# PEER gate products and diagonals made on GpSimd in place of VectorE, between the gathers of a 1-core Trainium2 decoder trunk

## The chip, the cores and the metric

One core of a Trainium2 (trn2) chip runs the whole program as one launch. The metric is the device time of one launch in microseconds (us); lower is better. The engines are named as in the profile: PE (TensorE), DVE (VectorE), ACT (ScalarE), POOL (GpSimd) and SP (SyncE).

## What is computed

A decoder trunk of two layers over 512 tokens of width 1024, in float32. Layer 0 mixes with HGRN2 and S5, layer 1 with a gated DeltaNet; each mixer is followed by a PEER expert layer, and the trunk ends with an RMSNorm. The change is in the PEER layer. Per token and head (8 heads) it selects 16 of 16384 experts, so 128 experts a token, each a row of `u_tab` and a row of `v_tab`:

```python
def block(args):
    xb, eb, gb = args
    act = jax.nn.gelu(jnp.einsum('td,tkd->tk', xb, u_tab[eb]).astype(jnp.float32), approximate=False)
    return jnp.einsum('tk,tkd->td', (gb * act).astype(xb.dtype), v_tab[eb])
```

## The kernel before, in words

**Tiles and rounds.** A tile is 128 tokens; two layers of 4 tiles give 8 tiles. A tile takes 8 rounds, and a round 16 gathers, so there are 64 rounds (`ROUNDS`) and 1024 gathers. A gather (L646) is an indirect DMA on GpSimd's queue: for each of 128 partitions it fetches one expert's row, 1024 numbers of `u` and 1024 of `v` side by side, 8 KB a partition. The 128 partitions of a gather are 64 tokens with two experts each. Rows go into a ring of 8 slots (`NS`), and from gather 736 on (`LONG_FROM`, round 46) of 15 (`NS_LONG`), since the seven further slots lie over buffers of the mixers.

**What one pair of rows goes through.** VectorE multiplies the `u` half of each row with the token and sums it (`dot`, L2172, the custom instruction of 128x1024). ScalarE takes the gelu of two dots at a time (`gelus`, L1408), so two gathers make a pair, and there are 512 pairs. VectorE multiplies gelu and gate into a pair of diagonal matrices `wdiag` (`weights`, L2183, two instructions of 128x64; `place` is the 0/1 pattern of a diagonal; four pairs of buffers, `PAIRS`). TensorE multiplies the diagonals with the `v` halves and adds up in PSUM (`values`, L756, 8 matrix multiplications of 128x512 a pair) and counts `v_free` up by two, which frees both slots: the gather that comes 8 (later 15) gathers on waits for it.

**What sets the order.** Every engine has a program written out in order, with semaphores between the engines. In each round VectorE, TensorE and ScalarE go through 16 slots of time; the pairs' work stands at fixed slots, and everything else (the mixers, the routing of the next rounds with `route`, `ids_across`, `gates`, query and score matrices) is dealt out between by numbers of slots (`Paced`). VectorE makes the diagonals of a pair just before the dot that follows the pair. ScalarE's gelu, TensorE's values and VectorE's diagonals each wait in their engine's order. GpSimd has nothing but gathers in the loop: the first of a round waits for the round's expert numbers (`ids_ready`), which VectorE writes after the tenth dot of the round before, and gather 736 waits for `xn_ready` 4, the last normalised input of the second PEER layer, after which the mixers' buffers are free.

**Mixers beside it.** The gathers of the first layer's PEER run beside the second half of layer 0's mixer and then beside the DeltaNet; by the trace this is so from 240 to 720, from 960 to 1480 and from 1760 to 2240 us. Between these and after 2240 us there is little beside the experts.

Of the kernel before, what the change touches and what calls it, by code (L numbers as in the profile page):

```python
# [17 lines left out]
ALU = mybir.AluOpType  # L18
# [3 lines left out]
P = 128  # L22
# [11 lines left out]
TOPK = 16  # L34
# [8 lines left out]
NS = 8  # L43
NS_LONG = 15
PAIRS = 4
HEADS = PH * TT
GT = 2 * P
ROUNDS = 2 * HEADS
# [122 lines left out]
LONG_FROM = 46 * TOPK  # L171


def slot_of(at):

    return at % NS if at < LONG_FROM else (at - LONG_FROM) % NS_LONG
# [4 lines left out]
for _i in range(ROUNDS * TOPK):  # L181
    _held = _uses.setdefault(slot_of(_i), [])
    SLOT_BEFORE[_i] = _held[-1] if _held else None
    SLOT_USE[_i] = len(_held) + 1
    _held.append(_i)


def rows_at(t, i):
# [92 lines left out]
def trunk(nc, xT, wall, glu_w, s5_b, s5_bt, s5_c, small, uv_tab, out):  # L281
    ctx = ExitStack()
    with ctx:
# [176 lines left out]
        wdiag = scr[:, 0, :].rearrange("p (b j c) -> p b j c", b=PAIRS, j=2)  # L460
# [7 lines left out]
        swap, place = sel[:, 0:P], sel[:, P:P + 64]  # L468
# [36 lines left out]
        gate = [rcol(352 + 16 * i, TOPK) for i in range(2)]  # L505
        gate_hi = rcol(448, 8)
        dots = [rcol(384 + 16 * i, TOPK) for i in range(2)]
        gelu = [rcol(416 + 16 * i, TOPK) for i in range(2)]
# [104 lines left out]
        @block.gpsimd  # L613
        def _(pool):
            own = Chain(pool, s["pool_own"])
            pool.memset(ident[:, :], 0.0)
            pool.memset(mean_d[:, :], 1.0 / D)
            pool.memset(mean_h[:, :], 1.0 / P)
            pool.memset(maskc[:, :], 1.0)
            own.link(pool.memset(ones[:, :], 1.0))  # L620
            pool.affine_select(out=ident[:, :], in_=ident[:, :], compare_op=ALU.not_equal, fill=1.0, base=0,
                               pattern=[[-1, P]], channel_multiplier=1)

            pool.affine_select(out=maskc[:, :], in_=maskc[:, :], compare_op=ALU.is_ge, fill=0.0, base=0,
                               pattern=[[1, P]], channel_multiplier=-1)
            pool.iota(iota16[:, :], [[1, TOPK]], base=0, channel_multiplier=0,
                      allow_small_or_imprecise_dtypes=True)
            row = scr[:, 0, 0:P].bitcast(I32)
            col = scr[:, 0, P:2 * P].bitcast(I32)
            pool.iota(row, [[0, P]], base=0, channel_multiplier=1)  # L630
            pool.iota(col, [[1, P]], base=0, channel_multiplier=0).then_inc(s["const_pool"], 1)
            pool.memset(lanes0, 0.0).then_inc(s["const_pool"], 1)


            def gather(g, k):

                at = g * TOPK + k
                if k == 0:
                    pool.wait_ge(s["ids_ready"], g + 1)
                    if g == 0:  # L640
                        pool.wait_ge(s["first_mm"], 4)
                if at == LONG_FROM:
                    pool.wait_ge(s["xn_ready"], 4)
                if SLOT_BEFORE[at] is not None:
                    pool.wait_ge(s["v_free"], SLOT_BEFORE[at] // 2 * 2 + 2)
                pool.indirect_dma_start(  # L646
                    out=whole_row(at), out_offset=None, in_=uv_tab,
                    in_offset=bass.IndirectOffsetOnAxis(ap=ids[g % 2][:, k:k + 1], axis=0)
                ).then_inc(arrived[slot_of(at)], 16)

            for r in range(ROUNDS):
                if r == 14:
                    row = zT[:, 0, 0:P].bitcast(I32)
                    col = zT[:, 0, P:2 * P].bitcast(I32)
                    pool.wait_ge(s["xn_ready"], 2)
                    pool.iota(row, [[0, P]], base=0, channel_multiplier=1)
                    pool.iota(col, [[1, P]], base=0, channel_multiplier=0).then_inc(s["const_pool"], 1)
                for k in range(TOPK):
                    gather(r, k)

# [1096 lines left out]
        def _(dve):  # L1759
            own = Chain(dve, s["dve_own"])  # L1760
# [3 lines left out]
            stt = dve.scalar_tensor_tensor  # L1764
# [299 lines left out]
            def route(g):  # L2064
# [62 lines left out]
                for at, _, dst, _ in both:  # L2127
                    m = dve.tensor_reduce(dst, at, AX.X, ALU.add)
# [43 lines left out]
                dve.tensor_tensor_reduce(u, u, xrep[:, k % 2, :], 1.0, 0.0, ALU.mult, ALU.add,  # L2172
                                         dots[g % 2][:, k:k + 1]).then_inc(s["dot_done"], 1)

            def weights(g, b):

                dve.wait_ge(s["gelu_ready"], 8 * g + b + 1)
                if b == 0:
                    dve.wait_ge(s["gate_found"], 2 * g + 2)
                if 8 * g + b >= PAIRS:  # L2180
                    dve.wait_ge(s["v_free"], 2 * (8 * g + b - PAIRS) + 2)
                for n in (2 * b, 2 * b + 1):
                    m = stt(wdiag[:, b % PAIRS, n % 2, :], place, gelu[g % 2][:, n:n + 1],  # L2183
                            gate[g % 2][:, n:n + 1].to_broadcast([P, 64]), ALU.mult, ALU.mult)
                m.then_inc(s["w_ready"], 1)

            def tile_done(t):

                yield 6
# [192 lines left out]
                next(nxt)  # L2382
            for r in range(ROUNDS + 1):
                for k in range(TOPK):
                    if r and k == 0:
                        weights(r - 1, 7)
                    if r < ROUNDS and k >= 2 and k % 2 == 0:
                        weights(r, k // 2 - 1)
                    if r < ROUNDS:
                        dot(r, k)  # L2390
                    if r == 0 and k == 0:
# [89 lines left out]
```

## Time and profile before

| what | us |
|---|---|
| median of 3 runs | 3191.61 (3190.18 to 3192.74) |
| profiled execution, its own time | 3205.82 |
| its span, first to last instruction | 3204.1 |
| busy: PE / DVE / ACT / POOL | 2522.7 / 2462.9 / 999.5 / 1177.8 |
| DMA: bytes, mean rate | 1185 MB, 370 GB/s |

Busy times and all rows below are of the profiled execution; durations in a group are means. A matrix multiplication's end is modelled by the profile, and spans on POOL are rough. A wait is put down to the engine whose signal came last. The DMA share is the mean busy share of 16 DMA engines.

### The profile page before, as it was taken

The numbers are of one execution on the slowest core, as the hardware profiler recorded it, in microseconds if no ns is written. First come the engines' busy times: TensorE is split into PE (matmuls) and PEld (weight loads), VectorE is DVE, ScalarE is ACT, GpSimd is POOL, SyncE is SP. The second block draws the span as 40 slices with busy tenths as digits, with TensorE's granted clock in tenths as the row PEclk, the third lists the DMA queues.
The fourth block names the chain that finished last, engine by engine and source line by source line (L and its number), as shares of the span: only waits on it lengthen the run. The fifth ranks groups of instructions, "written<-read, shape, count | busy, mean of one in ns | idle before, by whom it ended". The sixth has DMA issues, their size and how long they took to land.

```text
span 3204.1 us, 35672 instructions
## 1 busy us (share of the span) xinstructions
PE 2522.7 (79%) x11976; PEld 1414.4 (44%) x11976; DVE 2462.9 (77%) x7332; ACT 999.5 (31%) x1868; POOL 1177.8 (37%) x1041
## 2 busy tenths in 40 slices
PE   7879898686679889878877988988786767755665
PEld 6776554342236455545533656645442323221111
DVE  8647999778787778867677667888977677868874
ACT  3523333311114454462221445455321211121111
POOL 0003444344443333434343333333434344435442
PEclk8889998898879999999988999999997887788677
DMA  5129999999999999979999999999999999999996
GB/s 210 65 106 400 410 412 384 373 389 419 419 417 384 382 376 375 383 276 389 418 419 409 346 352 364 388 384 347 420 418 389 394 420 419 420 420 389 420 420 269
DMA packets 182393, 1185.08 MB, mean 370 GB/s; under 512 B 19648, under 2 KB 25792, under 8 KB 50880
## 3 DMA queue, kind: packets, MB, share of 16 engines
q0 software_dynamic: 147456, 1073.81, 82.7%
q1 hardware_dynamic: 34752, 108.98, 8.9%
q8 instruction: 95, 1.56, 0.2%
q14 instruction: 90, 0.74, 0.1%
HBM read 1180.61 MB, written 2.10 MB: 369 GB/s over the span
## 4 chain that ended last, share of the span: by engine, by line
PE 38%; DMA 26%; DVE 17%; ACT 7%; issue 7%; POOL 4%; another core or an unknown queue 1%; ACTq 0%; DVEq 0%; SPq 0%; POOLq 0%
DMA arena<-uv_tab,cols 26%; PE ps L756 13%; PE xps L689 7%; DVE arena L2172 6%; PE ps L689 4%; POOL arena L646 4%; DVE scr L2183 2%; ACT L1408 2%; PE xps L1114 1%; PE ps L728 1%; DVE arena L2267 1%; PE xps L1165 1%; PE xps L1188 1%; PE xps L1185 1%; DVE cols L2075 1%
## 5 line engine op out<-in xcount | busy, mean ns | idle before, releaser
L646 POOL DMA_INDIRECT arena<-uv_tab,cols x1024 | 1173.7, 1146 | 1970.2 <-PE ps L756 1306.3
L756 PE MATMUL ps<-arena,scr 128*64 128x512 f32 x4096 | 1211.4, 721 | 503.9 <-DVE scr L2183 478.5
L2172 DVE CUSTOM_DVE_ANT_0 arena<-arena 128x1024 f32<-128x1024 f32 x1024 | 1249.6, 1221 | 322.8 <-DMA arena<-uv_tab,cols 262.8
L756 PEld LDWEIGHTS ps<-arena,scr 128*64 128x64 f32 x4096 | 283.2, 154 | 1131.3 <-DVE scr L2183 660.0
L1408 ACT ACTIVATE cols<-cols 128x2 f32<-128x2 f32 x512 | 104.2, 203 | 1430.9 <-DVE cols L2172 1348.9
L2183 DVE SCALAR_TENSOR_TENSOR scr<-sel,cols 128x64 f32<-128x64 f32 x1024 | 243.6, 279 | 248.0 <-ACT cols L1408 230.3
L689 PE MATMUL xps<-arena,wring 128*128 128x256 f32 x1600 | 383.3, 387 | 6.0 <-ACT arena L1609 4.6
L689 PEld LDWEIGHTS xps<-arena,wring 128*128 128x128 f32 x1600 | 294.5, 191 | 94.0 <-issue 48.4
L689 PE MATMUL ps<-arena,wring 128*128 128x256 f32 x1152 | 274.4, 393 | 4.8 <-DVE arena L1785 4.1
L689 PEld LDWEIGHTS ps<-arena,wring 128*128 128x128 f32 x1152 | 221.2, 196 | 80.4 <-issue 45.6
L1408 ACT ACT_TABLE_LOAD x153 | 196.3, 1283 | 2.8
L2172 DVE DVE_READ_ACCUMULATOR2_ANT cols<- 128x1 f32 x1024 | 83.7, 82 | 0.0
L1165 PEld LDWEIGHTS xps<-arena 128*128 128x128 f32 x448 | 55.8, 195 | 50.6 <-DVE arena L2280 24.6
L1165 PE MATMUL xps<-arena 128*128 128x128 f32 x448 | 65.5, 290 | 15.4 <-DVE arena L2280 9.3
L1403 ACT ACT_TABLE_LOAD x56 | 71.8, 1283 | 1.0
L728 PE MATMUL ps<-ident,arena 128*64 128x128 f32 x512 | 41.7, 315 | 36.4 <-ACT arena L1397 36.0
L2075 DVE FIND_INDEX8 cols<-cols,arena 128x8 uint32<-128x128 f32 x256 | 69.8, 284 | 0.0
L2070 DVE MAX8 cols<-arena 128x8 f32<-128x128 f32 x256 | 61.6, 282 | 5.8 <-ACT arena L1537 5.5
L2267 DVE SCALAR_TENSOR_TENSOR arena<-arena,consts 128x256 f32<-128x256 f32 x144 | 63.1, 479 | 2.2 <-ACT arena L1596 1.6
L1114 PE MATMUL xps<-arena 128*128 128x256 f32 x256 | 63.2, 398 | 0.0
L728 PEld LDWEIGHTS ps<-ident,arena 128*64 128x64 f32 x512 | 34.3, 160 | 55.7 <-ACT arena L1397 47.2
L1785 DVE SCALAR_TENSOR_TENSOR arena<-h,consts,rt 128x256 f32<-128x256 f32 (+1 forms) x104 | 37.9, 416 | 25.9 <-ACT rt L1433 16.4
(445 smaller groups left out, 2822.7 us busy)
## 6 DMA issues: line engine op xcount, KB each, us to landing
wring<-wall SPq DMA_DIRECT2D x176, 512.0 KB
arena<-uv_tab,cols POOLq DMA_INDIRECT x1024
arena<-wall SPq DMA_DIRECT2D x16, 512.0 KB, 8.6
h<-xT SPq DMA_DIRECT2D x2, 1024.0 KB, 10.7
arena<-glu_w SPq DMA_DIRECT2D x2, 1024.0 KB
out<-arena SPq DMA_DIRECT2D x4, 512.0 KB
arena<-s_b SPq DMA_DIRECT2D x1, 512.0 KB, 9.3
arena<-s_bt SPq DMA_DIRECT2D x1, 512.0 KB, 9.9
```

What stands on the lines that cost most here:

```text
L646: pool.indirect_dma_start(out=whole_row(at), out_offset=None, in_=uv_tab, in_offset=bass.IndirectOffsetOnAxis(ap=ids[g % 2][:, k:k + 1], a ...
L689: mm = pe.matmul(o, wring[:, n % NSLOT, k, :], rhs[k], start=(first and k == 0), stop=(k == DC - 1), skip_group_check=True)
L728: mm = pe.matmul(side[64 * e:64 * e + 64, tl(k)], xn[:, 4 * (i % 2) + k, at:at + 64], ident[:, :], start=True, stop=True, skip_group_check ...
L756: mm = pe.matmul(ps[4 + half][64 * j:64 * j + 64, :], wdiag[:, b % PAIRS, j, :], pair_row(at + j, 1)[:, T * half:T * half + T], start=(g % ...
L1114: mm = pe.matmul(o, z_w[c][:, k, :], hm[:, k, :], start=(k == 0), stop=(k == DC - 1), skip_group_check=True)
L1165: mm = pe.matmul(ps[2][:, tl(j)], negA[:, tl(j)], inv[:, tl(j)], start=(j == 0), stop=(j == 3), skip_group_check=True)
L1403: act.activation(soft_e, sel_v, ACT.Exp, bias=soft_m, accum_out=soft_s).then_inc(s["soft_exp"], 1)
L1408: act.activation(gelu[g % 2][:, 2 * b:2 * b + 2], dots[g % 2][:, 2 * b:2 * b + 2], ACT.Gelu).then_inc(s["gelu_ready"], 1)
L2075: m = dve.max_index(top_i[:, c, lo:lo + 8], top_v[:, c, lo:lo + 8], keyed[:, c, :])
L2172: dve.tensor_tensor_reduce(u, u, xrep[:, k % 2, :], 1.0, 0.0, ALU.mult, ALU.add, dots[g % 2][:, k:k + 1]).then_inc(s["dot_done"], 1)
L2183: m = stt(wdiag[:, b % PAIRS, n % 2, :], place, gelu[g % 2][:, n:n + 1], gate[g % 2][:, n:n + 1].to_broadcast([P, 64]), ALU.mult, ALU.mult)
L2267: mm = stt(o, raw_in(i)[:, e, j:j + GT], conv_w[:, GH * i + 2 * p + e, j:j + 1], o, ALU.mult, ALU.add)
```

## The change

VectorE's `weights` is dropped with both of its calls. GpSimd gets `diagonals`, with the same waits: it multiplies two columns of the gelu tile with the gates in place (128x2), waits for that to be complete, and writes both diagonals of the pair in one product of 128x128. `DIAG_AT` puts the diagonals of pair p just ahead of gather 2p+7 in GpSimd's order; those of the last pairs stand behind the last gather. The wait for `xn_ready` moves from gather 736 to gather 744, the first one that writes to a slot over the mixers' buffers.

```diff
+DIAG_AT = {}
+for _p in range(ROUNDS * TOPK // 2):
+    DIAG_AT.setdefault(min(2 * _p + NS - 1, ROUNDS * TOPK), []).append(_p)
...
+            def diagonals(g, b):
+
+                two = slice(2 * b, 2 * b + 2)
+                pool.wait_ge(s["gelu_ready"], 8 * g + b + 1)
+                if b == 0:
+                    pool.wait_ge(s["gate_found"], 2 * g + 2)
+                if 8 * g + b >= PAIRS:
+                    pool.wait_ge(s["v_free"], 2 * (8 * g + b - PAIRS) + 2)
+                own.link(pool.tensor_tensor(gelu[g % 2][:, two], gelu[g % 2][:, two], gate[g % 2][:, two], ALU.mult))
+                pool.tensor_tensor(wdiag[:, b % PAIRS, :, :], place.unsqueeze(1).to_broadcast([P, 2, 64]),
+                                   gelu[g % 2][:, two].unsqueeze(2).to_broadcast([P, 2, 64]),
+                                   ALU.mult).then_inc(s["w_ready"], 1)
...
-                if at == LONG_FROM:
+                if at == LONG_FROM + NS:
                     pool.wait_ge(s["xn_ready"], 4)
+                for p in DIAG_AT.get(at, ()):
+                    diagonals(p // 8, p % 8)
...
+            for p in DIAG_AT[ROUNDS * TOPK]:
+                diagonals(p // 8, p % 8)
...
-            def weights(g, b):
...
-                for n in (2 * b, 2 * b + 1):
-                    m = stt(wdiag[:, b % PAIRS, n % 2, :], place, gelu[g % 2][:, n:n + 1],
-                            gate[g % 2][:, n:n + 1].to_broadcast([P, 64]), ALU.mult, ALU.mult)
-                m.then_inc(s["w_ready"], 1)
...
-                    if r and k == 0:
-                        weights(r - 1, 7)
-                    if r < ROUNDS and k >= 2 and k % 2 == 0:
-                        weights(r, k // 2 - 1)
```

The order of the instructions shows what stands behind what. On GpSimd, rounds 45 to 47 before (one row is a run of like gathers; `x15` is their count):

```order
L646 DMA arena<-uv_tab,cols 128x2048 [waits v_free,ids_ready]
L646 DMA arena<-uv_tab,cols 128x2048 [waits v_free] x15
L646 DMA arena<-uv_tab,cols 128x2048 [waits v_free,xn_ready,ids_ready]
L646 DMA arena<-uv_tab,cols 128x2048 [waits v_free] x7
L646 DMA arena<-uv_tab,cols 128x2048 x7
L646 DMA arena<-uv_tab,cols 128x2048 [waits v_free]
L646 DMA arena<-uv_tab,cols 128x2048 [waits v_free,ids_ready]
```

In the changed kernel, GpSimd around gathers 736 to 748 (L648 is the product of gelu and gate, L649 the one that writes the diagonals):

```order
L666 DMA arena<-uv_tab,cols 128x2048 [waits v_free]
L666 DMA arena<-uv_tab,cols 128x2048 [waits v_free,ids_ready]
L648 TENSOR_TENSOR cols<-cols 128x2 [waits v_free,gelu_ready]
L649 TENSOR_TENSOR scr<-sel,cols 128x128 [waits pool_own]
L666 DMA arena<-uv_tab,cols 128x2048 [waits v_free] x2
...
L648 TENSOR_TENSOR cols<-cols 128x2 [waits v_free,gate_found,gelu_ready]
L649 TENSOR_TENSOR scr<-sel,cols 128x128 [waits pool_own]
L666 DMA arena<-uv_tab,cols 128x2048 [waits v_free]
L666 DMA arena<-uv_tab,cols 128x2048 [waits xn_ready]
L648 TENSOR_TENSOR cols<-cols 128x2 [waits v_free,gelu_ready]
L649 TENSOR_TENSOR scr<-sel,cols 128x128 [waits pool_own]
```

Two products stand between every second gather and the next, so a gather now also stands behind the gelu of a pair, and a pair's diagonals behind the slot waits of earlier gathers; the wait for `xn_ready` has moved by eight gathers.

On VectorE, a piece of a DeltaNet round before (L2172 the dot with its accumulator read, L2183 the diagonals, L2280 a masked update of the DeltaNet, the others routing):

```order
L2280 COPY_PREDICATED arena<-arena 128x512 [waits negA_ready]
L2070 MAX cols<-arena 128x8 [waits dve_own]
L2070 MAX cols<-arena 128x8
L2183 SCALAR_TENSOR_TENSOR scr<-sel,cols 128x64 [waits v_free,gelu_ready]
L2183 SCALAR_TENSOR_TENSOR scr<-sel,cols 128x64
L2172 ISA arena,cols<-arena 128x1024 [waits arrived6]
L2172 ISA cols 128x1
```

The same piece in the changed kernel (line numbers are 10 to 22 higher):

```order
L2290 COPY_PREDICATED arena<-arena 128x512 [waits negA_ready]
L2092 MAX cols<-arena 128x8 [waits dve_own]
L2092 MAX cols<-arena 128x8
L2194 ISA arena,cols<-arena 128x1024 [waits arrived6]
L2194 ISA cols 128x1
```

The two instructions and their wait for the gelu are gone, and VectorE goes from the routing straight to the next dot. The orders of TensorE, ScalarE and SyncE are the same in both kernels.

## Rows read from the trace of the kernel before

**Rows 1.** Page, costliest groups: line, engine, operation, tiles, count | busy us, mean ns | idle before
```profile
L646 POOL DMA_INDIRECT arena<-uv_tab,cols x1024 | 1173.7, 1146 | 1970.2 <-PE ps L756 1306.3
L756 PE MATMUL ps<-arena,scr 128*64 128x512 f32 x4096 | 1211.4, 721 | 503.9 <-DVE scr L2183 478.5
...
L2183 DVE SCALAR_TENSOR_TENSOR scr<-sel,cols 128x64 f32<-128x64 f32 x1024 | 243.6, 279 | 248.0 <-ACT cols L1408 230.3
```

**Rows 2.** Busy time by stretch: length, PE, PEld, DVE, ACT, POOL (counts), PEclk, DMA share, GB/s
```profile
240.00:720.00 480.00, 415.55 (x2038) 245.03 (x2036) 399.24 (x1246) 145.29 (x258) 192.72 (x162) 0.93 0.98 394
720.00:960.00 240.00, 167.72 (x584) 67.25 (x584) 189.89 (x577) 37.54 (x85) 100.43 (x91) 0.81 1.01 419
960.00:1480.00 520.00, 443.07 (x2350) 277.83 (x2352) 406.17 (x1170) 247.88 (x464) 197.74 (x167) 0.93 0.93 366
1760.00:2240.00 480.00, 433.81 (x2270) 280.61 (x2268) 365.69 (x1045) 244.63 (x425) 168.77 (x149) 0.97 0.93 364
2400.00:2440.00 40.00, 29.44 (x98) 12.50 (x100) 30.62 (x94) 8.71 (x17) 18.59 (x18) 0.74 0.88 358
2560.00:2860.00 300.00, 203.89 (x716) 77.19 (x716) 234.37 (x693) 38.97 (x98) 132.57 (x121) 0.80 1.01 420
```

**Rows 3.** DVE's waits in 240:720, 960:1480, 1760:2240: total us, times, longest
```profile
DVE scr L2183 <- ACT cols L1408: 34.7, 21, 4.8
...
DVE scr L2183 <- ACT cols L1408: 77.8, 31, 8.7
...
DVE scr L2183 <- ACT cols L1408: 67.8, 34, 7.1
```

**Rows 4.** PE's waits in the same three stretches, in that order
```profile
PE ps L756 <- DVE scr L2183: 52.0, 24, 8.8
...
PE ps L756 <- DVE scr L2183: 46.1, 22, 4.9
...
PE ps L756 <- DVE scr L2183: 18.1, 13, 3.9
```

**Rows 5.** Groups of instructions on POOL, shapes kept apart
```profile
L632 POOL MEMSET arena<- 128x2064 f32 x1 | 1.8, 1808 | 0.0
...
L621 POOL TENSOR_SCALAR_AFFINE_SELECT ident<-ident 128x128 f32<-128x128 f32 x1 | 0.3, 287 | 0.2 <-POOL ones L620 0.2
...
L626 POOL IOTA iota<- 128x16 f32 x1 | 0.1, 145 | 0.0
```

**Rows 6.** Timeline, POOL, a gather and an iota behind it: start us, us
```profile
864.84 0.95 POOL L646 DMA_INDIRECT arena<-uv_tab,cols  x1 [0.30 <-issue]
...
865.81 0.25 POOL L656 IOTA arena<- 128x128 int32 x1
```

**Rows 7.** Timeline, one pair in a DMA-fed stretch
```profile
808.44 0.94 POOL L646 DMA_INDIRECT arena<-uv_tab,cols  x1 [2.29 <-PE ps L756]
809.13 1.22 DVE L2172 CUSTOM_DVE_ANT_0 arena<-arena 128x1024 f32<-128x1024 f32 x1 [0.74 <-DMA arena<-uv_tab,cols]
809.68 1.48 POOL L646 DMA_INDIRECT arena<-uv_tab,cols  x1 [0.30 <-issue]
...
810.40 0.20 ACT L1408 ACTIVATE cols<-cols 128x2 f32<-128x2 f32 x1 [3.50 <-DVE cols L2172]
...
810.94 0.47 DVE L2183 SCALAR_TENSOR_TENSOR scr<-sel,cols 128x64 f32<-128x64 f32 x2
```

**Rows 8.** Timeline, two pairs in a DeltaNet stretch
```profile
1115.23 1.94 PE L756 MATMUL ps<-arena,scr 128*64 128x512 f32 x8
...
1117.48 1.18 POOL L646 DMA_INDIRECT arena<-uv_tab,cols  x1 [3.31 <-PE ps L756]
...
1119.03 1.94 PE L756 MATMUL ps<-arena,scr 128*64 128x512 f32 x8
```

**Rows 9.** DVE's waits over the whole span: dots that wait for x rows
```profile
DVE arena L2172 <- ACT arena L1397: 47.2, 13, 6.9
```

**Rows 10.** Timeline, POOL: the gather that waits for the last xn
```profile
2422.08 1.58 POOL L646 DMA_INDIRECT arena<-uv_tab,cols  x1 [12.20 <-DVE arena L1785]
```

More of the change, by code:

```diff
@@ L2173, in dot @@
                                          dots[g % 2][:, k:k + 1]).then_inc(s["dot_done"], 1)
-            def weights(g, b):
[L2177 to L2181, printed above, removed]
-                for n in (2 * b, 2 * b + 1):
-                    m = stt(wdiag[:, b % PAIRS, n % 2, :], place, gelu[g % 2][:, n:n + 1],
-                            gate[g % 2][:, n:n + 1].to_broadcast([P, 64]), ALU.mult, ALU.mult)
-                m.then_inc(s["w_ready"], 1)
             def tile_done(t):
```

## The prediction

> **What bounds the kernel now.** I read the page's costliest groups first, then the busy time of the engines by stretch, then who waits for whom in three of these stretches, and last the timeline, where one pair of rows can be followed. In the groups, VectorE's diagonals are 243.6 us of work with 248.0 us of idle time just ahead of them, nearly all (230.3) for ScalarE's gelu [rows 1]. That is 0.48 us of work and 0.45 us of waiting for each of 512 pairs, 0.93 us together, and that is what leaves VectorE. What it is worth is read by stretch [rows 2]. In 720 to 960 us the DMA engines are full (share 1.01, 419 GB/s), and from 2560 us on again (420 GB/s): a gathered row of 128 x 8 KB takes 1.049 MB / 420 GB/s = 2.5 us there, a pair 5.0, and a faster engine gives nothing. In 240 to 720, 960 to 1480 and 1760 to 2240 us (1480 us, the mixers' stretches) the DMA share is 0.98, 0.93 and 0.93 and TensorE is busy 415.6 + 443.1 + 433.8 = 1292 us, 87%; VectorE is busy 1171 us and waits another 34.7 + 77.8 + 67.8 = 180.3 us for gelus in front of diagonals [rows 3], 91% together. So in half of the loop two engines are nearly full, and TensorE is the fuller one once VectorE's gelu wait is gone. TensorE's own idle time there is 188 us, of which 52.0 + 46.1 + 18.1 = 116.2 us are waits for diagonals [rows 4]. No more than these 116 us and a few small waits can come back in the mixers.
>
> **What leaves VectorE (gain).** The two instructions a pair and their wait go. In the DMA-fed stretches nothing comes of it: there VectorE waits for the next row anyway. In the mixers' stretches dots come earlier, and TensorE's 116.2 us shrink where VectorE was late, not where the gelu was: the gelu follows the dot, but stands in ScalarE's own order. The rows don't divide the two; between 0 and 116 I take half, **-58 us**.
>
> **What GpSimd adds, clean.** First product (2 elements a partition): below the 145 ns of the 16-element iota [rows 5], I take 0.13. Its completion wait: the one such link that shows is 0.2 us, in the row of the affine select [rows 5]. Second product (128 elements from two operands): no row has it. From below 0.287 us, the affine select with one operand of that size; from above three times that, 0.86. I take 0.40: the nearest row is the select, and a further operand at the big memset's 1808 ns / 2064 = 0.88 ns an element adds 0.11 [rows 5]. A compute instruction follows a gather after 0.02 us (864.84 + 0.95 to 865.81) [rows 6]. So gelu to diagonals takes 0.02 + 0.13 + 0.2 + 0.40 = 0.75 us; VectorE takes 0.81 (gelu ends 810.60, diagonals 811.41) [rows 7]. Clean, the two are even. The Trainium skill (GPSIMD Engine Reference, section 4.1 on engine selection) speaks against the move: two-input elementwise work is about 2x slower on GpSimd than on VectorE; an estimate by that rule is 2 x 0.47 = 0.94 us in place of 0.53 for the two products, and the sum below, with 0.41 us more on the 59 waits and on a quarter of the 239 pairs counted there, would be some 50 us higher.
>
> **Waiting for VectorE.** The gather that starts at 808.44, ahead of a dot, takes 0.94 us; the one at 809.68, inside the dot of 809.13 to 810.35, takes 1.48 and ends 0.81 after the dot [rows 7]. So a GpSimd instruction that comes during a dot waits for the dot's end; the gathers' mean of 1.146 us is 0.21 above the clean 0.94 [rows 1]. With two dots of 1.22 us in a pair of some 5.5 us (5.3 by the 91 gathers of 720 to 960 us [rows 2], 6.2 in the mixers) a product meets one in 45% of cases and then waits 0.61 on average: 0.27 for the first product, less for the second, which follows it: 0.45 a pair. Where the gelu comes last, diagonals are therefore 0.75 + 0.45 - 0.81 = 0.4 us later than now. TensorE waits for diagonals 24 + 22 + 13 = 59 times in the mixers [rows 4]: **+24 us**.
>
> **The new chain on GpSimd's queue.** In the 8-slot ring gather 2p+8 waits until TensorE has used pair p, and the diagonals of pair p+1 now stand behind that gather. From the end of pair p on TensorE to the start of pair p+1: 0.31 (1117.17 to 1117.48 [rows 8]) + 0.94 + 0.02 + 0.13 + 0.2 + 0.40 = 2.0 us, with 0.21 + 0.45 for dots 2.7. Before, VectorE could make diagonals up to four pairs ahead. The other work on TensorE covers 2.7 us in most pairs; in 1100 to 1140 us one gap in six is shorter, 1117.17 to 1119.03 = 1.86 [rows 8], short by 0.84, 0.14 us a pair. The mixers' stretches hold 162 + 167 + 149 = 478 gathers [rows 2], 239 pairs of 6.2 us each: **+34 us** (ends 0, if earlier dots elsewhere pay for it, and +80 with a second product of 0.86).
>
> **DMA-fed stretches with 8 slots** (720 to 960 us, and at most 680 in all: 240 to 2400 without the mixers' 1480). In [rows 7] the diagonals would come at 811.35 in place of 811.41, but the gather of 809.68 now stands behind them, 2 us later. Every second gather loses some 2 us of its lead out of a ring of 8 x 2.5 = 20 us. The queue stays filled unless a VectorE burst adds to it: **+8 us**; the ends are 0 and the 8% by which the mixers' share of 0.93 is below 1.01, 54 us.
>
> **Long ring and tile starts.** From 2400 us on 15 slots exist, but gather 2p+9 waits for gelu p+1, so GpSimd is at most 7 rows past the last pair that has its gelu. That still covers 17 us of transfers; a dot waits for a new tile's x rows 13 times, 6.9 us at most at a time and several in a row at a tile start [rows 9]. **+8 us** (0 to 47, all of that row). The other way, the gather that waited 12.20 us for the last xn at 2422 [rows 10] no longer does; 2400 to 2440 us ran at 358 GB/s in place of 420 [rows 2], 40 x (1 - 358/420) = **-6 us** (ends -6 and 0).
>
> **Sum:** -58 + 24 + 34 + 8 + 8 - 6 = +10 us on the profiled execution's 3205.8 us. That execution is 14.2 us above the median of 3191.6, so I expect 3202 us by the median. All other orders (TensorE, ScalarE, SyncE) are unchanged.
>
> **Rivals.**
> (a) *The relief wins.* VectorE gets 0.93 us of each 6.2 back in the mixers, and ScalarE there mostly waits for dots, so gelus come earlier too. Three quarters of 116 come back (-87), the new waits cost 24 + 16, the ring terms 8 + 8 - 6: -37 us, 3155. For it: VectorE at 91%. Against: TensorE at 87%. It decides if TensorE's wait for diagonals falls below half of 116 us.
> (b) *GpSimd becomes the bound.* Second product at 0.86 and both products behind whole dots: 2.0 + 0.46 + 0.21 + 1.2 = 3.9 us, with TensorE's 1211.4 / 512 = 2.37 us a pair [rows 1] 6.3 us, against (2400 - 240) / 368 = 5.9 now: +0.4 x 368 = +147, 3339. Against it: the 0.287 row.
> (c) *VectorE waits for GpSimd too.* A dot that comes during a product would wait for its end. No row shows it, since no GpSimd instruction that reads much runs beside dots now. Products of 0.53 us that meet a dot or another two-operand instruction in half of the pairs take back 0.27 of the 0.93 us, a third of the gain: +19, 3221. The Trainium skill (SBUF — State Buffer, "SBUF: two separate sides") has that rule: the port pair that both engines share is an exclusive lock for the whole instruction, either way; the gather behind the dot [rows 7] agrees in the one direction.
> (d) *It changes nothing.* The DMA queue hides both sides: 3192, within 0.2%, 6.4 us, which is about what a measurement of this kernel can tell from no change.
>
> **How the numbers follow.** Forecast 0.37; (a) 0.36; (d) 0.17; (b) 0.05; (c) 0.05. Slower is the forecast with (b) and (c), 0.47; faster 0.36; same 0.17. The two large terms, -58 and +58, are both uncertain by about half, so the range has to reach well into (a): 3148 to 3255 leaves out (b), the far end of (a) and a second product near 0.86. The forecast's own range is 3198 to 3230.
>
> **What would show it.** Right: the second product near 0.4 us with a tail of about 1.2 more; VectorE's wait for gelus gone and its idle time moved in front of dots; TensorE's wait for diagonals in the mixers about as large as now but with GpSimd as releaser; no gap in the gathers at 2410 to 2422; the DMA share in 720 to 960 us at 0.98 or more. Wrong: that share at 0.95 (then the chain of gather, products and TensorE binds), TensorE's wait below 60 us in the mixers (then (a)), or dots longer than 1.22 us (then (c)).

## The result, and the profile after

| what | us |
|---|---|
| changed kernel, median of 4 runs | 3257.51 (3236.63 to 3266.77) |
| before, median of 4 runs | 3191.52 (3190.18 to 3192.74) |
| ratio, with its 95% interval | 1.0197 (1.0178 to 1.0215) |
| profiled execution after, its own time (span) | 3236.63 (3234.9) |

The change costs 66 us, 2%. Slower was forecast as the likeliest sign, but the size was not: the median lies 55 us above the predicted 3202 and 2.5 us above the range's upper end of 3255 (by the ratio of 1.0197 the time is 3254, just within). The profiled execution is the lowest of the four, 30.8 us above the one of before (3205.82). So the trace accounts for some 31 us of the loss, and the other runs lost more than it shows.

The page after, busy time by engine, the chain that ended last, and the costliest groups (line, engine, operation, tiles, count | busy us, mean ns | idle before):

```profile
PE 2501.7 (77%) x11976; PEld 1396.4 (43%) x11976; DVE 2278.0 (70%) x6308; ACT 999.0 (31%) x1868; POOL 1659.0 (51%) x2065
...
PE 51%; DMA 19%; POOL 13%; DVE 6%; ACT 6%; issue 5%; POOLq 0%; ACTq 0%; SPq 0%; DVEq 0%
...
L778 PE MATMUL ps<-arena,scr 128*64 128x512 f32 x4096 | 1209.6, 720 | 613.1 <-POOL scr L649 612.3
L2194 DVE CUSTOM_DVE_ANT_0 arena<-arena 128x1024 f32<-128x1024 f32 x1024 | 1259.2, 1231 | 575.2 <-DMA arena<-uv_tab,cols 503.4
...
L648 POOL TENSOR_TENSOR cols<-cols 128x2 f32<-128x2 f32 x512 | 202.6, 396 | 409.6 <-ACT cols L1430 404.2
...
L649 POOL TENSOR_TENSOR scr<-sel,cols 128x128 f32<-128x128 f32 x512 | 264.0, 516 | 40.1
```

The change does what it says. VectorE's 1024 instructions of L2183 and their wait of 230 us for gelus [rows 1] are gone, and VectorE is busy 2278 us in place of 2463. It did not become faster for that: its idle time went in front of the dots, where it waits 503.4 us for rows that have not landed. Before, it was 262.8:

```profile
L2172 DVE CUSTOM_DVE_ANT_0 arena<-arena 128x1024 f32<-128x1024 f32 x1024 | 1249.6, 1221 | 322.8 <-DMA arena<-uv_tab,cols 262.8
```

TensorE waits 613.1 us ahead of its values, 504 before [rows 1], now for GpSimd. GpSimd, which was 4% of the chain that ended last, is 13% of it.

By stretch (length, then busy us and counts of PE, PEld, DVE, ACT, POOL, then PEclk, DMA share, GB/s), in the order of [rows 2]:

```profile
240.00:720.00 480.00, 406.47 (x2011) 237.50 (x2010) 368.20 (x1071) 145.46 (x257) 273.35 (x320) 0.95 0.98 394
720.00:960.00 240.00, 163.24 (x574) 65.83 (x574) 170.84 (x469) 37.00 (x84) 146.77 (x175) 0.82 1.00 402
960.00:1480.00 520.00, 428.44 (x2284) 264.05 (x2284) 368.98 (x982) 246.15 (x460) 281.69 (x329) 0.94 0.93 360
1760.00:2240.00 480.00, 429.86 (x2300) 279.30 (x2301) 331.58 (x880) 235.97 (x413) 248.06 (x292) 0.97 0.94 360
2400.00:2440.00 40.00, 33.65 (x140) 18.53 (x138) 26.94 (x73) 6.45 (x15) 24.90 (x30) 0.96 1.01 419
2560.00:2860.00 300.00, 204.82 (x756) 83.33 (x756) 210.85 (x579) 45.72 (x106) 164.27 (x232) 0.85 1.01 414
```

The row to read is the second. There the DMA engines were full at 419 GB/s [rows 2], and nothing could be gained or, it seemed, lost; now the rate is 402. The share of busy time, 1.00 beside 1.01, hardly tells it: the rate does. In 2400 to 2440 us, where the last `xn` had held up a gather, the rate rose from 358 to 419. TensorE's granted clock (PEclk, a mean over its two levels) is not behind the loss: it is 0.95, 0.82, 0.94 and 0.97 in the first four stretches, and was 0.93, 0.81, 0.93 and 0.97.

The trace can also be cut by rounds, from the start of one round's first dot to the start of a later one's, and for the last group to the end of the span. The stretches of time move when the kernel gets slower, the rounds do not. Times in us, of the profiled executions; the groups of rounds begin near 230, 662, 970, 1514, 1744, 2257 and 2428 us before:

```
rounds             0-8  9-15  16-26  27-31  32-41  42-45  46-63
before             432   307    545    229    513    172    776
changed            434   320    550    238    514    178    774
mixer beside it    yes    no    yes     no    yes     no     no
```

From the first dot on the kernel got 34 us longer (the first dot comes 3 us earlier). Of these 13 + 9 + 6 = 28 lie in the three groups that were fed by the DMA with 8 slots, and 2 + 5 + 1 = 8 in the mixers' groups, which are half of the loop; the long ring gained 2. With 8 rounds a tile and 4 tiles a layer, rounds 32 and later are the second layer's: from 1760 us on the mixer runs beside the second layer's experts, not the first's.

**One loop, followed in the timeline** (changed kernel; GpSimd, TensorE's values and a query product, one gelu and one dot; start us, us, engine, line):

```profile
811.15 1.94 PE L778 MATMUL ps<-arena,scr 128*64 128x512 f32 x8
...
813.02 3.72 PE L711 MATMUL ps<-arena,wring 128*128 128x256 f32 x16
...
816.67 1.94 PE L778 MATMUL ps<-arena,scr 128*64 128x512 f32 x8
...
817.27 0.20 ACT L1430 ACTIVATE cols<-cols 128x2 f32<-128x2 f32 x1
...
818.91 1.73 POOL L666 DMA_INDIRECT arena<-uv_tab,cols  x1 [2.41 <-PE ps L778]
...
820.67 0.20 POOL L648 TENSOR_TENSOR cols<-cols 128x2 f32<-128x2 f32 x1
820.95 0.40 POOL L649 TENSOR_TENSOR scr<-sel,cols 128x128 f32<-128x128 f32 x1
...
821.40 1.94 PE L778 MATMUL ps<-arena,scr 128*64 128x512 f32 x8 [1.71 <-POOL scr L649]
...
823.65 0.94 POOL L666 DMA_INDIRECT arena<-uv_tab,cols  x1 [1.15 <-PE ps L778]
824.61 0.20 POOL L648 TENSOR_TENSOR cols<-cols 128x2 f32<-128x2 f32 x1
824.86 1.23 DVE L2194 CUSTOM_DVE_ANT_0 arena<-arena 128x1024 f32<-128x1024 f32 x1 [2.09 <-DMA arena<-uv_tab,cols]
824.89 1.45 POOL L649 TENSOR_TENSOR scr<-sel,cols 128x128 f32<-128x128 f32 x1
...
826.40 1.94 PE L778 MATMUL ps<-arena,scr 128*64 128x512 f32 x8 [2.74 <-POOL scr L649]
```

Values of pair p end at 818.61; the gather that waited for the slots they free starts at 818.91; its 1.73 us over, the products of pair p+1 follow, although their gelu had ended at 817.47; TensorE, which waited 1.71 us, starts pair p+1 at 821.40, 4.73 us after pair p. The next turn takes 5.00. A pair of rows takes 5.0 us on the DMA engines, 5.3 with the other transfers between (91 gathers in 240 us before [rows 2]). The turn before took 5.52 (from 811.15), as TensorE was at a query product of 3.72 us when the diagonals came. So in these turns values, gather and products go round in a closed loop that takes about as long as the transfers, and a ring that has lost its lead can hardly get it back. That the queue runs dry shows in the rate of 720 to 960 us in 40 slices of 6 us, first before, then after:

```profile
GB/s 419 423 414 418 421 423 421 415 421 422 419 414 418 425 412 425 416 422 421 421 412 420 420 421 421 419 419 421 410 421 423 421 410 412 416 415 420 420 419 415
```

```profile
GB/s 421 419 418 419 421 421 418 418 422 420 396 377 401 284 356 374 412 416 423 386 395 369 378 414 418 429 418 418 419 421 416 419 421 416 426 377 386 388 295 416
```

Before, no slice is below 410. After, the first ten slices are full too, and from 780 us on there are spells down to 284.

### The profile page after: what moved, and what is told of

Read it like the earlier page. It is cut to its first block, busy times and chain, and to the rows that moved or that the text cites. A ratio compares the mean times of both kernels' runs of the same rounds, so it can differ in the third digit from the quotient of the medians.

```text
span 3234.9 us, 35672 instructions
## 1 busy us (share of the span) xinstructions
PE 2501.7 (77%) x11976; PEld 1396.4 (43%) x11976; DVE 2278.0 (70%) x6308; ACT 999.0 (31%) x1868; POOL 1659.0 (51%) x2065
## 4 chain that ended last, share of the span: by engine, by line
PE 51%; DMA 19%; POOL 13%; DVE 6%; ACT 6%; issue 5%; POOLq 0%; ACTq 0%; SPq 0%; DVEq 0%
PE ps L778 22%; DMA arena<-uv_tab,cols 19%; PE xps L711 9%; POOL arena L666 6%; PE ps L711 6%; POOL scr L649 4%; POOL cols L648 3%; DVE arena L2194 3%; PE xps L1136 2%; PE xps L1210 1%; PE xps L1187 1%; PE xps L1207 1%; PE ps L750 1%; ACT L1430 1%; PE xps L972 1%
## 5 line engine op out<-in xcount | busy, mean ns | idle before, releaser
L666 POOL DMA_INDIRECT arena<-uv_tab,cols x1024 | 1188.2, 1160 | 1103.9 <-PE ps L778 756.8
L778 PE MATMUL ps<-arena,scr 128*64 128x512 f32 x4096 | 1209.6, 720 | 613.1 <-POOL scr L649 612.3
L2194 DVE CUSTOM_DVE_ANT_0 arena<-arena 128x1024 f32<-128x1024 f32 x1024 | 1259.2, 1231 | 575.2 <-DMA arena<-uv_tab,cols 503.4
L648 POOL TENSOR_TENSOR cols<-cols 128x2 f32<-128x2 f32 x512 | 202.6, 396 | 409.6 <-ACT cols L1430 404.2
L649 POOL TENSOR_TENSOR scr<-sel,cols 128x128 f32<-128x128 f32 x512 | 264.0, 516 | 40.1
L2290 DVE COPY_PREDICATED arena<-arena,xps 128x512 f32<-128x512 uint32 x72 | 48.8, 725 | 49.8 <-PE xps L1210 43.9
L2285 DVE SCALAR_TENSOR_TENSOR arena<-arena 128x512 f32<-128x512 f32 x16 | 11.1, 694 | 73.1 <-ACT arena L1631 73.1
```

What stands on the lines that cost most here:

```text
L648: own.link(pool.tensor_tensor(gelu[g % 2][:, two], gelu[g % 2][:, two], gate[g % 2][:, two], ALU.mult))
L649: pool.tensor_tensor(wdiag[:, b % PAIRS, :, :], place.unsqueeze(1).to_broadcast([P, 2, 64]), gelu[g % 2][:, two].unsqueeze(2).to_broadcast ...
L666: pool.indirect_dma_start(out=whole_row(at), out_offset=None, in_=uv_tab, in_offset=bass.IndirectOffsetOnAxis(ap=ids[g % 2][:, k:k + 1], a ...
L778: mm = pe.matmul(ps[4 + half][64 * j:64 * j + 64, :], wdiag[:, b % PAIRS, j, :], pair_row(at + j, 1)[:, T * half:T * half + T], start=(g % ...
```

## The experiments

In the expectations the theories are told with each run. The main one by then: the loss is the chain on GpSimd's queue, a pair's products behind a gather that waits for the pair before. The changed kernel's 3257.51 us stand from the result above; the kernel before was timed anew with each set of runs and is the second number of each comparison.

**1. The wait for `xn`, moved alone** (kernel before):

```diff
-                if at == LONG_FROM:
+                if at == LONG_FROM + NS:
                     pool.wait_ge(s["xn_ready"], 4)
```

> The kernel before with one part of the change alone: the wait for the last normalised input stands ahead of gather 744, not 736; VectorE makes the diagonals as before. Both theories expect the same: the 12.2 us wait at 2422 us goes, 2400 to 2440 us runs near 420 GB/s in place of 358, and the time falls by about 6 us (0 to 10) below the kernel before.

3188.71 against 3192.04, ratio 0.9986 (0.9975 to 0.9998): -3 us. The row of 2400 to 2440 us:

```profile
2400.00:2440.00 40.00, 28.70 (x101) 12.01 (x101) 34.05 (x102) 7.59 (x17) 19.72 (x18) 0.79 1.01 419
```

The rate there is the expected 419. The time shows half of the expected 6 us, at the edge of what can be measured. By rounds, 46 to 63 take 770 us in place of 776, but that is mostly the one execution of before: runs 2 and 6 below, in which the gather still waits 11.5 and 11.3 us for the last `xn`, take 771 and 772 there. So the gap is closed, and by the time it was worth some 3 us (1 to 8 by the interval).

**2. Gathers late as in the change, products on VectorE** (kernel before; every second gather waits for the gelu that the changed kernel's products wait for):

```diff
+                if at % 2 == 1 and at >= NS - 1:
+                    pool.wait_ge(s["gelu_ready"], (at - NS + 1) // 2 + 1)
```

> The kernel before, with GpSimd's waits for the gelus at the places where the change has its diagonals, and nothing else: VectorE still makes the diagonals, GpSimd makes none. Theory 1 (the chain: the diagonals of pair p+1 stand behind gather 2p+8, which waits for TensorE's use of pair p) expects 0 to +12 us against the kernel before, since no diagonals stand behind a slot's wait. Theory 2 (the lead: gathers that wait for a gelu come too late, the queue runs dry) expects most of the change's loss, +30 us or more, with the DMA share in 720 to 960 us at 402 GB/s as in the changed kernel.

3192.81 against 3192.04, ratio 1.0004 (0.9992 to 1.0017). The rate in 720 to 960 us is 415 GB/s, not the 402 that the second theory expects. That a gather stands behind a gelu costs nothing that can be measured, and the theory that the lost lead of the gathers is the loss falls.

**3. The diagonals one gather earlier** (changed kernel):

```diff
-    DIAG_AT.setdefault(min(2 * _p + NS - 1, ROUNDS * TOPK), []).append(_p)
+    DIAG_AT.setdefault(min(2 * _p + NS - 2, ROUNDS * TOPK), []).append(_p)
```

> The changed kernel with the diagonals of a pair one gather earlier on GpSimd's queue: ahead of gather 2p+6, so no longer behind a wait for TensorE's use of the pair before, but the gathers' lead is one row shorter. Theory 1 (the chain) expects it to be faster than the changed kernel by 20 us or more, 3200 to 3235 us, with TensorE's wait for diagonals in 720 to 960 us well under 76 us. Theory 2 (the lead) expects it to be slower than the changed kernel by 10 us or more, with the rate in 720 to 960 us below 402 GB/s.

3188.0 against 3192.04, ratio 0.9985 (0.9973 to 0.9996). One position in GpSimd's order is worth the whole loss of 66 us; of the 4 us below the kernel before, 3 can be run 1's edit, which is part of the change. Pair p+1's products now stand ahead of gather 2p+8, which waits for pair p, and behind gather 2p+7, which waits for pair p-1 only. Who waits for whom in 720 to 960 us (us in total, times, longest), first the changed kernel, then this one:

```profile
POOL arena L666 <- PE ps L778: 80.6, 44, 3.3
PE ps L778 <- POOL scr L649: 76.3, 33, 3.1
DVE arena L2194 <- DMA arena<-uv_tab,cols: 66.3, 65, 4.0
...
POOL cols L648 <- ACT cols L1430: 1.6, 2, 1.0
```

```profile
POOL cols L648 <- ACT cols L1430: 72.6, 38, 3.1
PE ps L778 <- POOL scr L649: 70.9, 30, 4.0
DVE arena L2194 <- DMA arena<-uv_tab,cols: 62.0, 70, 2.0
...
POOL arena L666 <- PE ps L778: 3.1, 5, 0.9
```

In the changed kernel GpSimd's queue stands at gathers that wait for slots (80.6 us), and the products behind them find their gelu ready (1.6 us). Here the products wait for their gelu (72.6 us), which is the data they need, and the gathers find their slot free (3.1). TensorE's own wait did not fall well under 76 us as expected: it is 70.9, and before it was 71.1, so in this stretch it does not tell the kernels apart. The rate does:

```profile
720.00:960.00 240.00, 167.83 (x590) 67.70 (x588) 175.74 (x493) 37.67 (x85) 129.06 (x184) 0.81 1.01 418
```

**4. The ceiling: no products at all** (kernel before):

```diff
-                pe.wait_ge(s["w_ready"], 8 * g + b + 1)
+                pe.wait_ge(s["w_ready"], min(8 * g + b + 1, PAIRS))
+                pe.wait_ge(s["gelu_ready"], 8 * g + b + 1)
...
             def weights(g, b):
+                if 8 * g + b >= PAIRS:
+                    return
```

> The kernel before without products: after the first four pairs nobody writes diagonals, TensorE goes by the gelu alone and uses the old ones (the gates, the gelus and so the sums of later pairs are left out). It shows what VectorE's 0.93 us a pair is worth if the work went nowhere. The prediction's term was -58 us for the relief, plus some 0.5 us a pair that TensorE's wait is shorter: 3110 to 3150 us. If the DMA and TensorE bind anyway, 3180 to 3192 us, and the move had nothing to win.

3138.99 against 3192.04, ratio 0.9829 (0.9813 to 0.9846): -53 us. That is the most that VectorE's 0.93 us a pair can be worth, since TensorE no longer waits for products either. By rounds the mixers' groups give 10 + 24 + 18 = 52 us of the 66 that lie between the two profiled executions (the one of before is 14 us above its median), and the group from round 46 on 9. Two of the mixers' stretches:

```profile
960.00:1480.00 520.00, 462.61 (x2446) 292.24 (x2445) 394.00 (x1052) 256.90 (x483) 202.30 (x177) 0.94 0.95 382
1760.00:2240.00 480.00, 434.34 (x2326) 278.24 (x2326) 354.91 (x939) 246.96 (x441) 182.61 (x158) 0.98 0.96 382
```

Both rates are up by 16 to 18 GB/s from [rows 2].

**5. The products on ScalarE** (kernel before; `weights` leaves VectorE, GpSimd has its gathers alone):

```diff
...
+                for n in (2 * b, 2 * b + 1):
+                    m = act.activation(gelu[g % 2][:, n:n + 1], gelu[g % 2][:, n:n + 1], ACT.Identity,
+                                       scale=gate[g % 2][:, n:n + 1])
+                own.link(m)
+                for n in (2 * b, 2 * b + 1):
+                    m = act.activation(wdiag[:, b % PAIRS, n % 2, :], place, ACT.Identity,
+                                       scale=gelu[g % 2][:, n:n + 1])
+                m.then_inc(s["w_ready"], 1)
...
```

> The kernel before with the gates and diagonals made by ScalarE right behind the pair's gelu (four small instructions); VectorE and GpSimd make none, and no wait for another engine stands between gelu and diagonals but the buffers'. By theory 1 (the chain) the relief of VectorE is worth up to the 53 us that the run without products gave, less ScalarE's added time: four instructions of some 0.2 us a pair in the mixers, where ScalarE's lateness counts. 3145 to 3185 us. If the loss of the change came from losing VectorE as the maker (its place in the order), this would be 3192 us or slower.

3188.69 against 3193.71, ratio 0.9985 (0.9974 to 0.9995): 4 us short of the expected range. The four activations are dearer than assumed (groups, mean ns):

```profile
L1420 ACT ACTIVATE scr<-sel,cols 128x64 f32<-128x64 f32 x1024 | 300.4, 340 | 16.6
...
L1416 ACT ACTIVATE cols<-cols 128x1 f32<-128x1 f32 x1024 | 246.4, 288 | 17.0
```

They put 2 x 288 + 2 x 340 ns = 1.26 us between the gelu and the values. As in run 3, the likely account is that the relief of VectorE is there and a longer way from gelu to TensorE takes it back. With the late `xn` wait of run 1 on top (both diffs together):

> The run with ScalarE's diagonals, with the wait for the last normalised input ahead of gather 744: the two parts that each gave 3 to 5 us add up if they are independent, 3181 to 3187 us; if the ring refills anyway, 3188 us as with ScalarE's diagonals alone.

3187.32 against 3192.34, ratio 0.998 (0.997 to 0.999): the two small gains hardly add up.

**6. Products that nobody waits for** (kernel before, with two products of the same shapes at the change's places in GpSimd's order, from constants into a spare buffer, without the wait for the gelu):

```diff
+                if at % 2 == 1 and at >= NS - 1:
...
+                    own.link(pool.tensor_tensor(spare[:, 0:2], ones[:, 0:2], ones[:, 2:4], ALU.mult))
+                    pool.tensor_tensor(spare[:, P:2 * P].rearrange("p (j c) -> p j c", j=2),
+                                       place.unsqueeze(1).to_broadcast([P, 2, 64]),
+                                       spare[:, 0:2].unsqueeze(2).to_broadcast([P, 2, 64]),
+                                       ALU.mult).then_inc(own.sem, 1)
```

> The kernel before, VectorE making the diagonals, and GpSimd doing two products of the change's shapes at the change's places into a spare buffer, from constants, waiting for nothing and awaited by nobody. Theory 1 (the chain) expects 0 to +8 us against the kernel before. Theory 3 (GpSimd's time and the shared port: products lengthen the gathers' queue and hold up VectorE's two-operand instructions) expects +25 us or more and dots above 1.25 us on average.

3204.86 against 3193.71, ratio 1.004 (1.0024 to 1.0056): +11 us, between the two theories. The dots' group:

```profile
L2181 DVE CUSTOM_DVE_ANT_0 arena<-arena 128x1024 f32<-128x1024 f32 x1024 | 1262.4, 1234 | 304.8 <-DMA arena<-uv_tab,cols 264.8
```

A dot takes 1234 ns in place of 1221 (the changed kernel's 1231), 13 us over all. VectorE does wait for GpSimd's products, but little: all that products at these places cost by being there is a sixth of the 66 us.

**7. The second product made twice** (changed kernel):

```diff
+                own.link(pool.tensor_tensor(wdiag[:, b % PAIRS, :, :], place.unsqueeze(1).to_broadcast([P, 2, 64]),
+                                   gelu[g % 2][:, two].unsqueeze(2).to_broadcast([P, 2, 64]),
+                                   ALU.mult))
```

> The changed kernel with the product that writes the diagonals made twice, one behind the other: 0.48 us more a pair in GpSimd's chain. Theory 1 expects the whole of it on the path in the DMA-fed stretches with 8 slots, some 160 pairs, and part of it in the 240 pairs of the mixers: +60 to +130 us against the changed kernel, 3310 to 3385 us, and almost nothing from 2440 us on, where the ring has 15 slots and no slot's wait stands ahead of the diagonals.

3438.98 against 3193.71, ratio 1.0783 (1.0716 to 1.0849): 181 us above the changed kernel, more than the expected 130 at most. The copy adds 0.70 us of work (509 + 704 ns by the groups of both, 516 before) and a link of 0.08 to each of 512 pairs, 0.78 x 512 = 399 us; 45% of it came through to the time. In rounds 9 to 15, where the DMA feeds 56 pairs, all of it did: by the table of run 8 they take 365 - 320 = 45 us longer than in the changed kernel, beside 56 x 0.78 = 44. From round 46 on, where almost nothing was expected, it costs 14 us. DMA-fed and mixers' stretches both show it:

```profile
720.00:960.00 240.00, 156.58 (x511) 62.64 (x508) 146.89 (x399) 28.84 (x68) 147.64 (x189) 0.77 0.94 349
...
1760.00:2240.00 480.00, 380.96 (x1759) 223.14 (x1758) 297.57 (x785) 169.61 (x303) 267.96 (x351) 0.89 0.91 342
```

**8. The same second copy with the diagonals one gather earlier** (run 3 and run 7 together):

> The run with early diagonals (ahead of gather 2p+6), with the product that writes the diagonals made twice. Theory 1 expects little of the 0.48 us to count, since TensorE's use of the pair before no longer stands ahead of it: +5 to +35 us against the run with early diagonals, 3193 to 3223 us, well under half of what the same doubling costs the changed kernel. If GpSimd's time as such is what counts (theory 3), both doublings cost the same.

3264.38 against 3193.71, ratio 1.0228 (1.0208 to 1.0247): 76 us above run 3, where 5 to 35 were expected. The copy that cost 181 us inside the loop costs 76 outside, and where it lies differs:

```
rounds                    0-8  9-15  16-26  27-31  32-41  42-45  46-63
run 3                     432   303    543    228    507    175    773
run 8 (run 3 + copy)      439   305    564    232    520    176    788
run 7 (changed + copy)    464   365    598    260    545    190    788
```

In the DMA-fed groups the copy costs 2 + 4 + 1 = 7 us outside the loop and, against the changed kernel, 45 + 22 + 12 = 79 inside. In the mixers' groups it costs 41 us even outside, and 109 inside. Outside, TensorE's waits for diagonals in the mixers' stretches rise from 127 us (run 3) to 158: there a later signal from gelu to TensorE tells, whatever the order. The long ring loses 15 as well; why is not shown. The list of DMA issues gives the depth of the queue in one number, the median us from a gather's issue to its landing (the last one). In 720 to 960 us, of the changed kernel, run 3, run 7 and run 8:

```profile
arena<-uv_tab,cols POOLq DMA_INDIRECT x87, 9.0
```

```profile
arena<-uv_tab,cols POOLq DMA_INDIRECT x92, 11.3
```

```profile
arena<-uv_tab,cols POOLq DMA_INDIRECT x76, 7.6
```

```profile
arena<-uv_tab,cols POOLq DMA_INDIRECT x90, 9.8
```

With the products on VectorE it is 13.5 (run 1) and 13.2 (run 2). A gather that lands sooner found fewer ahead of it. The rates there go with it: 418 GB/s at 13.5 us (run 1), 415 at 13.2 (run 2), 418 at 11.3 (run 3), 416 at 9.8 (run 8), 402 at 9.0 (the changed kernel) and 349 at 7.6 (run 7). Down to 9.8 us the queue holds; at 9.0 it runs dry in spells.

**9. The work divided: gates ahead of the gelu on GpSimd, gelu on ScalarE** (kernel before with `weights` dropped and run 1's edit). GpSimd writes place times gate, which needs no gelu, just ahead of gather 2p+5; ScalarE multiplies the two diagonals in place right behind the gelu:

```diff
+    PLACE_AT.setdefault(min(2 * _p + NS - 3, ROUNDS * TOPK), []).append(_p)
...
+            def place_gates(g, b):
...
+                pool.tensor_tensor(wdiag[:, b % PAIRS, :, :], place.unsqueeze(1).to_broadcast([P, 2, 64]),
+                                   gate[g % 2][:, two].unsqueeze(2).to_broadcast([P, 2, 64]),
+                                   ALU.mult).then_inc(s["gates_placed"], 1)
...
+                act.wait_ge(s["gates_placed"], 8 * g + b + 1)
+                for n in (2 * b, 2 * b + 1):
+                    at = wdiag[:, b % PAIRS, n % 2, :]
+                    m = act.activation(at, at, ACT.Identity, scale=gelu[g % 2][:, n:n + 1])
+                m.then_inc(s["w_ready"], 1)
```

> A version that follows from theory 1: GpSimd multiplies the diagonal pattern with the gates into the pair's buffers ahead of gather 2p+5, which waits for no gelu; ScalarE multiplies the two diagonals with the gelus in place right behind the pair's gelu. VectorE makes none, and no slot's wait stands between gelu and diagonals. The wait for the last normalised input is ahead of gather 744. Theory 1 expects it below the kernel before: ScalarE's added time is two instructions in place of four, so 3165 to 3185 us; the bound is the 3139 us of the run without products. If GpSimd's time as such is what costs, 3195 us or more, as in the run with idle products.

3158.73 against 3192.34, ratio 0.9897 (0.9882 to 0.9913): 33.6 us faster than before, beyond the expectation, 29 below the last run of 5, in which ScalarE makes all four products, and 99 below the changed kernel. Groups and windows:

```profile
L776 PE MATMUL ps<-arena,scr 128*64 128x512 f32 x4096 | 1198.6, 714 | 497.1 <-ACT scr L1434 496.7
...
L647 POOL TENSOR_TENSOR scr<-sel,cols 128x128 f32<-128x128 f32 x512 | 344.8, 673 | 106.1 <-DVE cols L2180 85.3
...
L1434 ACT ACTIVATE scr<-scr,cols 128x64 f32<-128x64 f32 x1024 | 300.4, 340 | 32.9 <-POOL scr L647 15.5
```

```profile
960.00:1480.00 520.00, 450.89 (x2418) 283.70 (x2418) 394.40 (x1023) 305.44 (x652) 257.41 (x258) 0.95 0.94 374
```

The GpSimd product is slower than ever here, 673 ns, for dots in its way, and it does no harm: ScalarE waits 15.5 us in all for it. Behind the gelu stand only 2 x 340 ns on the engine that made the gelu. By rounds the mixers' groups take 424, 532 and 500 us in place of 432, 545 and 513, and the rest is unharmed (304, 229, 172, 766). What the last group gains, 10 us, is mostly the execution of before: run 1 takes 770 there.

## Why the prediction was right in part and missed the size

**The sign, and the cause.** Slower held the largest chance, 0.47 against 0.36 for faster, and the chain that the text gave for it, of gather, products and TensorE on GpSimd's queue, is the cause: run 3 takes the products out of it, and the loss is gone. The sign is in part luck: the +10 us were what remained of -58 and +58 in the mixers and small terms, and in the trace most of the loss lies outside the mixers.

**The term that failed** is the +8 us for the DMA-fed stretches with 8 slots. It reads: "Every second gather loses some 2 us of its lead out of a ring of 8 x 2.5 = 20 us. The queue stays filled unless a VectorE burst adds to it". That counted the lost lead once. Run 2 shows that lead alone is indeed worth nothing. But the loop, which the text worked out for the mixers only, runs in these stretches too. With its own durations (0.31 + 0.94 + 0.02 + 0.20 + 0.08 + 0.40, and 1.94 of values) it is 3.9 us clean, and 4.7 to 5.0 in the two turns above, where a gather or a product met a dot; a pair of transfers takes 5.0 to 5.3. So there is hardly any slack from which a lead could be rebuilt. The term measured +28 by rounds, and against run 3 the loop is worth 320 + 238 + 178 - 303 - 228 - 175 = 30. The prediction had this loop as rival (b), at 5 in 100, but at worst prices and against 5.9 us, the mean pair of the whole 8-slot part, not at ordinary prices against the DMA's 5.0 to 5.3.

**The mixers' terms**, -58 + 24 + 34 = 0, came to +8 by rounds, and that the sum is so near is luck. Relief and later products together gave -8, the distance from before to run 3 in these groups (1482 - 1490 us), where -58 + 24 = -34 was forecast. The loop gave 16, from run 3 to the change (1498 - 1482), where 34 was forecast. The two errors, +26 and -18, mostly cancel. How the -8 divides is not shown: run 4 gave -52 for the relief (1438 - 1490), near the forecast's half of 116, but it also frees TensorE from the wait for products. All of these are differences of single executions; up to round 45 the kernel before and runs 1 and 2 agree within 2 us in each group, from 46 on within 6.

**Long ring, tile starts and `xn`**: +8 - 6 = +2 forecast, -2 measured, which is within what single executions differ by from round 46 on. The gap in the gathers at 2410 to 2422 us is gone as forecast; run 1 puts it at some 3 us, where 6 were forecast.

**The prices.** A second product of 0.40 us is exactly what the timeline shows clean. The first takes 0.20, not 0.13, and the link 0.08, not 0.2: with the second 0.68 us, where 0.73 was taken. With dots in the way the means are 0.396 + 0.516 us, 0.32 above clean; 0.45 was taken. The rule of the Trainium skill (GPSIMD Engine Reference, section 4.1) that two-input work is about twice as slow on GpSimd as on VectorE gave an estimate of 0.94 us for the two products. Clean they are 0.60 against VectorE's 0.47 [rows 7], 1.3 times; the means, 0.91 us together, come near the rule, by waiting for dots.

**The other rivals.** (a), the relief wins, asked for TensorE's wait in the mixers to fall below 60 us from 116.2 [rows 4]. It rose to 62.7 + 75.8 + 32.9 = 171.4:

```profile
PE ps L778 <- POOL scr L649: 62.7, 38, 5.2
...
PE ps L778 <- POOL scr L649: 75.8, 42, 6.0
...
PE ps L778 <- POOL scr L649: 32.9, 23, 2.9
```

(c), dots that wait for products, exists: dots are 10 ns longer on average. In the changed kernel 77 dots start inside a product that writes diagonals; they take 1.32 us on average, in place of 1.22. The longest wait:

```profile
859.24 0.40 POOL L649 TENSOR_TENSOR scr<-sel,cols 128x128 f32<-128x128 f32 x1
859.27 1.44 DVE L2194 CUSTOM_DVE_ANT_0 arena<-arena 128x1024 f32<-128x1024 f32 x1 [0.61 <-DMA arena<-uv_tab,cols]
```

The other way round, the product of 824.89 starts inside the dot of 824.86 and takes 1.45 us in place of 0.40. The one that comes second waits, in both orders some 0.15 us less than what the first still has to run (0.22 of 0.37 us here, 1.05 of 1.20 there). The Trainium skill (SBUF — State Buffer, "SBUF: two separate sides") tells of a lock that the first comer holds; the trace agrees in both orders but for these 0.15 us. The price of it is the +11 us of run 6 at most. (d), no change, is out: the loss is ten times its 6.4 us.

**The sign that was to show it wrong** was a DMA share of 0.95 in 720 to 960 us. The share stayed at 1.00 while the rate fell by 4% and VectorE's wait for rows rose there from 45.9 to 66.3 us. The line of before:

```profile
DVE arena L2172 <- DMA arena<-uv_tab,cols: 45.9, 69, 1.9
```

The sign was badly chosen; rate and time from issue to landing would have told.

**What stays open.** The trace is of an execution at 3236.63 us; the others took 3255.72 to 3266.77. Their mean granted clock is 0.881 to 0.884, that of the profiled one 0.896; whether that is a cause or comes of TensorE's waiting is not shown. A loop with hardly any slack could make a kernel this sensitive, and run 3, without the loop, spreads over 16 us in ten runs. But no trace of a run near 3260 was taken, so where its other 20 to 30 us lie is not shown.

## What to carry to other kernels

Work that is moved onto an in-order queue stands behind every wait already there: write out the loop it closes (here slot wait, gather, products, TensorE, slot) and hold its clean length, and its length with contention, against the pace of the resource that feeds it, in every stretch. One place earlier in that order was worth 66 us here. In the DMA-fed part a second copy of the product cost 79 us inside the loop and 7 outside. Better still, split the work by what it needs: the part that does not need the late signal goes ahead of it on the idle engine, and only the rest stands behind it, on the engine that makes the signal.

## What the runs showed of the hardware that was not expected

- GpSimd's short products are not far from VectorE's (0.60 us a pair, against 0.47): 0.20 us for 128x2, 0.40 us for 128x128 from two broadcast operands, 0.08 us from the end of one to the start of the next that waits for it. Those of the changed kernel that start inside a dot take 0.80 us (128x2, 140 of 512) and 1.35 us (128x128, 56 of 512) on average, and the gather at 818.91 takes 1.73 in place of 0.94.
- Short activations on ScalarE are not short: 288 ns for 128x1 and 340 ns for 128x64, each with a scale read from a column (run 5). Sixty-four times the elements cost 52 ns more. The Trainium skill (ScalarE: Activation LUTs, "What ACT_TABLE_LOAD costs") gives some 280 ns and 0.833 ns an element for an activation with one operand read from a column. An estimate by it, 281 and 333 ns, agrees with the rows within 7 ns.
- The busy share of the DMA engines hides a dry queue: 1.00 at 402 GB/s and still 0.94 at 349 (runs of the changed kernel and run 7), against 1.01 at 419.
